# A two-block transformer kernel: the latent queries' sum of squares inside the scores of the head ahead, and the result turned and stored by chunks of features

## The edit

The queries' sum of squares stands behind the third score group of the head ahead, and ScalarE takes its root ahead of the exponentials. The result is turned by chunks of features into four PSUM banks; ScalarE copies six chunks, VectorE two, and two DMAs store half of the features each.

```diff
+            for n in range(2):
+                c = slice(n * S, (n + 1) * S)
+                sp.wait_ge(sems["out_act"], OUT_ACT if n else KC // 2)
+                if n:
+                    sp.wait_ge(sems["out_dve"], KC - OUT_ACT)
+                sp.dma_start(rows_out[:, :, c], out_sb[:, :, c]).then_inc(sems["stored"], 16)
...
                 def mla_sums():
-                    head_sum(ONES, MLA_W, squared="mla_sq")
...
+                def query_sum():
+                    head_sum(ONES, MLA_W, squared="mla_sq")
...
                         count("wide_full")
+                        if q == 2 and h < HEADS_2 - 1:
+                            query_sum()
...
                 mla_values()
+                query_sum()
                 mla_sums()
...
-            for j in range(TT):
-                for half in range(2):
-                    if past := count("out_copied", lag=2):
-                        pe.wait_ge(sems["out_copied"], past)
-                    turn4(wide[half], [x[:, half * 4 + c, j * P:(j + 1) * P] for c in range(4)], "out_full")
+            pe.wait_ge(sems["acc_freed"], count("acc_freed", 0, lag=1))
+            for c in range(KC):
+                if c >= 4:
+                    pe.wait_ge(sems["out_act"], c - 3)
+                if c == KC - 1:
+                    pe.wait_ge(sems["acc_freed"], count("acc_freed", 0))
+                turn4(wb[c % 4], [x[:, c, j * P:(j + 1) * P] for j in range(TT)], "out_full")
...
                 def mla_hi(h):
-                    head_rstd(MLA_W, MLA_W)
...
                     if h < HEADS_2 - 1:
                         mla_squares(h + 1)
+                        head_rstd(MLA_W, MLA_W)
                     for q in range(TT):
...
+            for c in range(OUT_ACT):
+                act.wait_ge(sems["out_full"], count("out_full"))
+                fn(out_sb[:, :, c * P:(c + 1) * P], wb[c % 4].rearrange("p (t f) -> p t f", t=TT), ACT.Copy).then_inc(sems["out_act"], 1)
...
+            for c in range(OUT_ACT, KC):
+                dve.wait_ge(sems["out_full"], c + 1)
+                nc.vector.tensor_copy(out_sb[:, :, c * P:(c + 1) * P], wb[c % 4].rearrange("p (t f) -> p t f", t=TT)).then_inc(sems["out_dve"], 1)
```

More of the change, by code:

```diff
@@ L56 @@
 MAX_DISTANCE_2 = 128
+OUT_ACT = 6
 IN_COLS = 2720
@@ L275, in build_program @@
             "gate_done xb_ready xb_hi xb_lo lam_act lam_dve gate_full r_done a_done w_mid w_done v_done mult_done b_mid scanned hs32 "
-            "out_full out_copied stored "
+            "out_full out_act out_dve stored "
             "rope_in mem_in mn_ready mn_stored mn_in m_hi m_lo f2_full f2_copied f2_stored bias2_spread lam2_d lam2_a lam2_full bd_in bd_cut "
@@ L677, in _ @@
                 layer(i)
-            sp.wait_ge(sems["out_copied"], count("out_copied", 2 * TT))
-            sp.dma_start(out.rearrange("b (t p) d -> p (b t) d", p=P), out_sb[:]).then_inc(sems["stored"], 16)
+            rows_out = out.rearrange("b (t p) d -> p (b t) d", p=P)
+            for n in range(2):
[4 more added lines that the diff above has]
+                sp.dma_start(rows_out[:, :, c], out_sb[:, :, c]).then_inc(sems["stored"], 16)
+            count("stored", 16)
             sp.wait_ge(sems["stored"], count("stored", 16))
@@ L1525, in _ @@
                 layer(i)
-            if past := count("acc_freed", 0):
-                pe.wait_ge(sems["acc_freed"], past)
-            for j in range(TT):
-                for half in range(2):
-                    if past := count("out_copied", lag=2):
-                        pe.wait_ge(sems["out_copied"], past)
-                    turn4(wide[half], [x[:, half * 4 + c, j * P:(j + 1) * P] for c in range(4)], "out_full")
+            pe.wait_ge(sems["acc_freed"], count("acc_freed", 0, lag=1))
[5 more added lines that the diff above has]
+                turn4(wb[c % 4], [x[:, c, j * P:(j + 1) * P] for j in range(TT)], "out_full")
         @block.scalar
@@ L2317, in _ @@
                 layer(i)
+            for c in range(OUT_ACT):
+                act.wait_ge(sems["out_full"], count("out_full"))
+                fn(out_sb[:, :, c * P:(c + 1) * P], wb[c % 4].rearrange("p (t f) -> p t f", t=TT), ACT.Copy).then_inc(sems["out_act"], 1)
+                act.wait_ge(sems["out_act"], count("out_act"))
         @block.vector
@@ L3196, in _ @@
                 layer(i)
[L3197 to L3201, removed]
+            for c in range(OUT_ACT, KC):
+                dve.wait_ge(sems["out_full"], c + 1)
+                nc.vector.tensor_copy(out_sb[:, :, c * P:(c + 1) * P], wb[c % 4].rearrange("p (t f) -> p t f", t=TT)).then_inc(sems["out_dve"], 1)
+                dve.wait_ge(sems["out_dve"], count("out_dve"))
             dve.wait_ge(sems["bd_in"], count("bd_in", 16 * 2 * HEADS_2))
```

## What the kernel has to compute

```python
def latent_attention(c_q, c_kv, k_r, pos, cq_g, ckv_g, w_uq, w_ukv, q_g, k_g, out_g):
    q = (rms_norm_2(c_q, cq_g) @ w_uq).reshape(b, s, MLA_HEADS, MLA_NOPE + MLA_ROPE)
    ...
    q = rms_norm_2(q, q_g)
    k = rms_norm_2(k, k_g)
    ...
        logits = jnp.einsum('bqhd,bkhd->bhqk', q, k, preferred_element_type=jnp.float32) * scale
        logits = jnp.where(chunk_mask(q_pos, k_pos), logits, -jnp.inf)
        p = jax.nn.softmax(logits, axis=-1)
        return jnp.einsum('bhqk,bkhd->bqhd', p.astype(v.dtype), v)
```

## Baseline

| what | before |
| --- | --- |
| median of 3 runs | 3227.07 us (3226.19 to 3227.21) |
| the profiled execution's own time, its span | 3227.1 us, 3225.3 us |
| TensorE busy | 3073.9 us (95%) |
| VectorE, ScalarE, GpSimd busy | 50%, 44%, 23% |
| granted TensorE clock | 0.974 of full speed |
| last DMA, 2048 KB, issue to landing | 7.1 us |

### Its profile

One profiled execution on the slowest core, in us unless ns is written; L12 is line 12 of the kernel. 1 busy time (PEld: TensorE's weight loads), 2 busy tenths in 40 slices (PEclk: granted clock), 3 DMA queues, 4 the chain that ended last, 5 costly groups with the idle time before them and its releaser, 6 DMA issues.

```text
span 3225.3 us, 43605 instructions
## 1 busy us (share of the span) xinstructions
PE 3073.9 (95%) x13579; PEld 2426.8 (75%) x13579; DVE 1623.8 (50%) x2411; ACT 1434.0 (44%) x2100; POOL 736.5 (23%) x508
## 2 busy tenths in 40 slices
PE   8999999899999999999989979999999998899998
PEld 6888887688887777888767757788877775678886
DVE  6544454575566877565576464411135646441113
ACT  4333333453334764333366664522245666543223
POOL 2333332100000000000022213344442230334444
PEclk9999999999999999999999989999999999899999
DMA  5332222243332232423322102233341220223333
GB/s 158 105 102 86 86 74 76 88 121 98 97 92 78 72 111 79 136 81 106 82 53 60 55 27 66 59 93 96 92 127 50 53 74 8 66 72 94 95 92 123
DMA packets 489863, 273.03 MB, mean 85 GB/s; under 512 B 9534, under 2 KB 479750, under 8 KB 489320
## 3 DMA queue, kind: packets, MB, share of 16 engines
q1 hardware_dynamic: 485048, 264.52, 28.5%
q10 hardware_dynamic: 4656, 6.58, 0.6%
HBM read 267.75 MB, written 12.21 MB: 87 GB/s over the span
## 4 chain that ended last, share of the span: by engine, by line
issue 56%; PE 30%; POOL 11%; DVE 2%; ACT 1%; POOLq 0%; ACTq 0%; DMA 0%; DVEq 0%
PE acc L741 9%; PE acc L742 9%; PE acc L747 7%; POOL s_w_lo L710 5%; POOL s_w_lo L709 5%; PE acc L744 1%; PE wide L768 1%; PE misc L742 0%; PE misc L741 0%; PE misc L747 0%; DVE s_sc L2513 0%; PE wide L741 0%; PE wide L742 0%; POOLq L109 0%; PE misc L768 0%
## 5 line engine op out<-in xcount | busy, mean ns | idle before, releaser
L741 PE MATMUL acc<-s_h_hi,s_w_hi 128*128 128x512 f32 (+1 forms) x1920 | 790.4, 412 | 32.7 <-DVE s_h_lo L2347 11.2
L742 PE MATMUL acc<-s_h_lo,s_w_hi 128*128 128x512 f32 (+1 forms) x1920 | 756.4, 394 | 0.0
L709 POOL TENSOR_TENSOR s_w_lo<-s_raw,s_w_hi 128x512 fp32r<-128x512 f32 x212 | 275.2, 1298 | 2064.1 <-ACT s_w_hi L1548 2063.0
L747 PE MATMUL acc<-s_h_hi,s_w_lo 128*128 128x512 f32 (+1 forms) x1680 | 662.9, 395 | 0.0
L1548 ACT ACTIVATE s_w_hi<-s_raw 128x1024 fp32r<-128x1024 f32 x386 | 409.4, 1061 | 370.6 <-DVE s_x L3182 210.8
L741 PEld LDWEIGHTS acc<-s_h_hi,s_w_hi 128*128 128x128 f32 x1920 | 364.8, 190 | 134.1 <-issue 35.7
L742 PEld LDWEIGHTS acc<-s_h_lo,s_w_hi 128*128 128x128 f32 x1920 | 365.2, 190 | 87.8 <-issue 11.8
L747 PEld LDWEIGHTS acc<-s_h_hi,s_w_lo 128*128 128x128 f32 x1680 | 319.5, 190 | 73.9
L692 POOL TENSOR_TENSOR s_w_lo<-s_raw,s_w_hi 128x1024 fp32r<-128x1024 f32 x80 | 191.5, 2394 | 410.6 <-ACT s_w_hi L1548 409.2
L710 POOL TENSOR_TENSOR s_w_lo<-s_raw,s_w_hi 128x512 fp32r<-128x512 f32 x212 | 278.6, 1314 | 0.0
L741 PE MATMUL acc<-s_hid_hi,s_w_hi 128*128 128x512 f32 x704 | 278.1, 395 | 0.0
(11 more groups left out here) (472 smaller groups left out, 5374.4 us busy)
## 6 DMA issues: line engine op xcount, KB each, us to landing
s_raw<-w_ff SPq DMA_DIRECT2D x128, 512.0 KB, 4.0
s_raw<-ffn_w_up SPq DMA_DIRECT2D x96, 512.0 KB, 3.9
s_raw<-attn_w_qkv SPq DMA_DIRECT2D x72, 512.0 KB, 3.8
s_raw<-ffn_w_down SPq DMA_DIRECT2D x48, 512.0 KB, 4.0
s_raw<-w_in SPq DMA_DIRECT2D x48, 512.0 KB, 4.0
s_raw<-lru_w_in SPq DMA_DIRECT2D x16, 512.0 KB, 3.9
s_raw<-w_out SPq DMA_DIRECT2D x16, 512.0 KB, 4.1
s_bd<-bias_by_head SPq DMA_DIRECT2D x24, 256.0 KB, 4.7
```

Source lines behind the costliest of these rows:

```text
L709: pool.tensor_tensor(w_lo_b[s][:, 0:h, :], raw_b[s][:, 0:h, :], w_hi_b[s][:, 0:h, :].bitcast(F32), ALU.subtract)
L741: mm(out, ahi, bhi, start=start, stop=False, **kw)
L742: mm(out, ahi, blo, start=False, stop=False, **kw)
L747: mm(out, alo, bhi, start=False, stop=stop, **kw)
```

## Timing with the edit

The kernel needs nearly the same time, 0.35% less.

The changed kernel took 3218.43 us (median of 7 runs, 3213.07 to 3219.80), the kernel before 3227.55 us beside it (median of 7, 3226.19 to 3232.24). The ratio is 0.9965, 95% interval 0.9953 to 0.9976: 0.0035 x 3227.55 = 11.3 us less, between 7.7 and 15.2.

What follows compares the result with a forecast made beforehand. The kernel was taken as bound, where the first part acts, by a chain between ScalarE and VectorE, not by TensorE. Forecast: 3227.1 - 7.5 (latent) - 7 (tail) = about 3213 us, range 3207.5 to 3219.5.

Steps and rivals of the forecast that it cites:

- Latent part: Latent attention: queries' sum and root moved into ScalarE's idle time give 1.25 us per head, 3 heads, 2 layers, about 7.5 us.
- the first exponential slips by some 0.2 us: Latent heads: with the root ending about 2692.55, the first exponential slips 0.2 us from 2692.32, leaving 1.25 of 1.46 us.
- Tail: Program end: ScalarE copies from 3207.5, first store near 3210.6, last copy near 3213, end near 3218.4: 7 us gained.
- The rival: Latent heads: late sum slips exponentials by 1.46 us beyond the root's gain, 9 us lost, about 3229 us; chance slower 0.04.

## Afterwards

### Why the prediction held, and which of its steps missed

**The main cause.** Two gains of about 6 us each that add up: the queries' root taken in ScalarE's idle time ahead of the exponentials, and at the end the copies done earlier and the store split in two. With only the sum and the root of the latent queries moved the kernel took 6.1 us less than before (interval 3.2 to 9.0); with only the new turn and store of the result 5.8 us less (2.9 to 8.7); with both 11.3 us less (7.7 to 15.2). In the profiles the latent attention got 7.4 us shorter and the tail 7.1 us. Of the 7.4 us, 3.76 lie in the six heads whose sum and root were moved, and 3.64 in the last head of each layer, where TensorE ran longer at full clock.

**Latent part: the mechanism.** The prediction said that the heads are bound by a chain between ScalarE and VectorE, and that the queries' root (1.46 us) leaves that chain when it is taken in ScalarE's idle time ahead of the exponentials. The path was right: with the sum moved on TensorE but the root left behind the exponentials, the stages took 61.20 and 61.11 us, as before (61.65 and 61.09), against 57.75 and 57.59 with both moved. Its worth was not: the forecast was 1.25 us in each of six heads, 7.5 us, and these heads gave half of that.

**The step that failed: "the first exponential slips by some 0.2 us" in every head.** It was read from the second head of layer 2 and came out for the third alone. The root needs the sum, and the sum comes behind the third score group, so how far the root fits into the idle time depends on when TensorE gets there. The exponentials lost 1.41, 0.82 and 0.24 us in the three heads of layer 2 (1.49, 0.92 and 0.25 in layer 1), and the heads (from keys to keys) got shorter by 0.07, 0.72 and 1.27 us instead of three times 1.25; in layer 1 the first got 0.19 us longer, the others 0.61 and 1.28 us shorter. In the first two heads TensorE made part of the products ahead of the scores at half clock, and the sum came later against VectorE and ScalarE: it began 0.85 and 1.45 us ahead of the maxima instead of the third head's 2.03. In the first head these products had been as slow before. In the second it was new, as the same matmul of the changed kernel and then of the kernel before shows:

```profile
2682.70 0.63 PE L749 MATMUL acc<-s_cql,s_w_hi 128*96 128x512 f32 x1
```

```profile
2685.33 0.39 PE L742 MATMUL acc<-s_cql,s_w_hi 128*96 128x512 f32 x1
```

With the sum one score group earlier the same three heads of layer 2 were 1.8 us shorter together, and in the second and third the exponential waited for its maximum again.

**What made up for it, by luck.** The term still came out at 3.90 + 3.50 = 7.4 us against 7.5 forecast, because a gain that was not forecast stood in for the missing one. The last head has no sum to move, and yet it was 1.44 us shorter in layer 2 (14.19 to 12.75) and 2.20 in layer 1 (14.84 to 12.64). From its keys to its first score product it took 3.69 us before and after; the gain lies behind that. These are the first score product of that head in layer 2, in the kernel before, in the changed one, and with the sum one group earlier:

```profile
2715.87 0.47 PE L1359 MATMUL wide<-s_h_hi 96*128 96x128 f32 x1 [4.46 <-DVE s_al L2809]
```

```profile
2711.02 0.33 PE L1368 MATMUL wide<-s_h_hi 96*128 96x128 f32 x1 [3.03 <-DVE s_al L2827]
```

```profile
2710.38 0.41 PE L1368 MATMUL wide<-s_h_hi 96*128 96x128 f32 x1 [2.61 <-DVE s_al L2827]
```

These windows, first of the kernel before and then of the changed kernel, show the granted clock (PEclk, behind the busy times of TensorE, its weight loads, VectorE, ScalarE and GpSimd) in its scores:

```profile
2716.00:2719.00 3.00, 3.00 (x14) 3.00 (x14) 1.95 (x5) 1.76 (x5) 0.00 (x0) 0.50 0.01 3
2719.00:2722.00 3.00, 3.00 (x10) 2.30 (x9) 1.06 (x2) 1.10 (x4) 0.00 (x0) 0.50 0.00 0
```

```profile
2711.00:2712.50 1.50, 1.48 (x12) 1.48 (x13) 1.50 (x4) 1.23 (x2) 0.00 (x0) 1.00 0.00 0
2712.50:2715.00 2.50, 2.50 (x11) 2.21 (x10) 0.99 (x3) 1.70 (x6) 0.00 (x0) 0.54 0.01 3
```

Before, all four groups ran at half clock (0.50, 1.2 GHz) behind 4.46 us without a matmul; after, the first two and part of the third ran at full clock (1.00, 2.4 GHz) behind 3.03 us without one. It came in both layers of all three kernels with this placement (the changed one, that with the latent part alone and that with one store), always behind 3.03 or 3.04 us. It does not follow from the shorter pause alone: with the sum one group earlier TensorE paused only 2.61 us there, ran at half clock nevertheless, and the last head of layer 2 took 14.12 us. Why the clock stayed up in the one case and not in the other stays open. And about 1.0 us of layer 1's gain went back soon after, when a sum of squares behind the latent attention took 2.07 us, at half clock, where it had taken 1.12 us, behind the same wait of 3.61 us. The Trainium skill, page "TensorE: Matmul & The Clock Gate", section "Part 1: The HAM clock gate", says that the half-rate state is the default and that activity releases it, with a moment that varies from run to run; the 0.50 behind the pauses and the differing times behind the same wait of 3.61 us agree.

**Tail: right in mechanism, and in size with two small errors that cancelled.** The prediction said that ScalarE is free to copy while VectorE still has chores, at about 0.75 us a copy, and that a first store goes out behind four copies. Forecast were copies that end near 9.0 us behind the last addition, 5.4 us from there to the end, 7 us gained. Measured were 8.80 us, 5.4 us and 21.34 - 14.20 = 7.1 us. ScalarE stood 0.80 us ahead of its first copy, which had no term, and then took 0.62 us a copy (3.75 for six) instead of 0.75. With one store behind all copies the stretch was 16.17 us: 5.2 us of the gain come with the new turn and copies, and 2.0 us from the first half being under way early. How much of the 5.2 us is ScalarE copying while VectorE still has chores, and how much the four PSUM banks, no run tells apart. By its ratio the tail alone gave 5.8 us, with an interval that holds 7.

**The rival did not come.** The forecast's way to a slower kernel was that the exponentials slip by 1.46 us more than the root gives back, in all six heads: 9 us lost. No slip was that long. The longest, in the first heads (1.49 and 1.41 us), only cancelled the 1.46 us given back: these heads took 19.10 against 18.91 us in layer 1 and 18.93 against 19.00 in layer 2.

**The total.** Forecast was 3213 us, 14.1 us less than before; the median was 3218.43, 11.3 us less by the ratio, though the profiled execution took 3213.74. The sum was taken from a median of three runs of before, 3227.07 us, and the changed kernel's own executions spread over 6.7 us (3213.07 to 3219.80). This spread lies in part in stretches that the change does not touch. With one store, a difference that acts only at the very end, the profiled execution was 2.0 us behind that of the changed kernel at 66 us and 5.3 us behind at 1865 us. The prediction had no term for it; the range, 3207.5 to 3219.5 us, held it. Without the 3.64 us of the last heads, which were not forecast, the median would by this estimate have been 3218.43 + 3.64 = 3222.1 us, outside the range.

### What to carry to other kernels

Work moved into an engine's idle time pays only as far as its input is there by then: compare the start of the idle time with the end of the producer in every repetition, since they can differ by more than a microsecond from one head to the next. A producer may also be put too early: a pause of 0.72 us on TensorE inside the scores was followed by half clock, and with the sum there the stage took 63.25 us in the profiled execution, the longest of eleven, against 61.09 with no change. At the end of a program, give the copies to the engine that is free first, and issue the first part of the store as soon as it is whole.

### What the runs showed of the hardware that was not expected

TensorE's clock behind pauses of a few microseconds is not settled by their length in these traces: 0.50 behind 4.46 us (before) and 2.61 us (sum one group earlier), 1.00 at first behind 3.03 us (the changed kernel) in the same place of the program, and each the same in both layers. It decided 1.4 us of a head in layer 2 and 2.2 us in layer 1.

In the tail of the changed kernel one of VectorE's last operations on operands in SBUF took 1.75 us (L2365 at 3200.65) where one of the same form took 0.75 us at 3198.31. From 3198.40 on GpSimd was at work on the weights' low parts, and its operations took 1.52 to 1.78 us instead of 1.29. The kernel before shows the same (1.75 and 0.74 us). The page "SBUF — State Buffer" of the Trainium skill, section "Who interferes with whom", says that a VectorE instruction with two inputs in SBUF contends with a GpSimd instruction that reads SBUF; the rows agree, but no run here separated the two. VectorE's copies out of PSUM kept their 0.69 us, before and after.
